# The second block's router stretch re-ordered, a 17th weight slot, and expert rows dealt in runs of 1 KB

## The chip, the cores and the metric

One core of one Trainium2 chip runs the whole program: two layers of a first transformer block, then two layers of a second one, on 256 tokens of width 1024 in float32. The metric is device time in microseconds. The kernel before took 1891.93 us (median of three runs, 1891.62 to 1892.55). TensorE (PE) does the matrix products, VectorE (DVE) and ScalarE (ACT) the rest; SyncE (SP) issues every transfer, and all of them go through one queue in order.

## The reference, cut to what matters

The first block is attention in three branches and a convolved feed-forward part; the change touches only the order of two casts in it. The second block ends with this:

```
x = layer_norm(ALPHA * x + mix, ln1_g, ln1_b)
g_idx = top 1 of softmax(x @ w_rg + b_rg)              # one of 4 groups
e_val, e_idx = top 2 of softmax(that group's 8 expert logits); e_val /= sum(e_val)
y[token] = sum over its 2 experts e of
           g_val * e_val * (silu(x @ w_g[e]) * (x @ w_u[e])) @ w_d[e]
ple = sigmoid(x @ w_ple_gate) * (p @ w_ple)
x = layer_norm(ALPHA * x + y + ple, ln2_g, ln2_b)
```

There are 32 experts; `w_g` and `w_u` are 1024x256 and `w_d` 256x1024 each, 1 MB apiece, so a layer reads 96 MB of expert weights. The first block's part that matters is `x = x + merged @ w_out`.

## The kernel before, in words

Everything is written out by hand, engine by engine: each engine's program is a list of instructions with waits on semaphores, and an engine that waits holds up all that stands behind it. The SP queue is such a list too.

**Ordinary weights** (`Stream`) come in chunks of 1 MB through three slots `raw`; ACT rounds a chunk to `w_hi` (line 232), DVE computes the rest `w_lo` (line 237), and PE does three products per tile (lines 278 to 280). A slot is loaded again when DVE is done with it. The output projection has four chunks: `wo00`, `wo10`, `wo01`, `wo11` (column half, then row half). The list of ACT and DVE says which chunk is cast between the turned tiles `mT0` and `mT1` of the merged branches: `wo10` before `mT1`, then `wo01` and `wo11` behind it. Both blocks have this piece.

**The router stretch** of the second block (lines 2600 to 2675 on PE, 3060 to 3134 on DVE): norm of token tile 0, PE turns it (`nTt0`), ACT and DVE copy a half each to `nT`; then PE does both column halves of `p @ w_ple` (`pl0`, `pl1`), the router's logits of tile 0 (line 2647), the turn and logits of tile 1. DVE picks group and experts; `selected` releases five small float32 products with a triangle and a matrix of ones (lines 2660 to 2664) that give each token's rank among its expert's tokens and each expert's count. DVE turns ranks into a 0/1 matrix `rows01` (line 2247).

**The experts** (`Experts`) go in 8 quads of 4 experts, up to 32 tokens each. For a quad, PE gathers the tokens by a product of `x` with `rows01` (line 2084, 16 matmuls that each run as two instructions), `hidden` multiplies by the four gates and then the four ups (line 2114), `turn`, `down` (line 2138), `give` sends the result back to the tokens (line 2155). In two quads the products with `w_ple_gate` stand between (line 2168). If an expert has more than 32 tokens, a loop for the rest runs at the end; all engines read that flag (`overflow`) just before it.

Expert weights need no cast. They go to a ring of 16 slots of 1 MB (`E_RING`), made of space that the attention has left, so the first loads wait for parts of the attention and of the output projection; from the 17th load on (`load_again`, issued at line 2041) a load waits until PE has used the chunk 16 places earlier. The order of loads is G0-3, U0-3, G4-7, U4-7, D0-3, G8-11 and so on.

The gather and the weights agree on how the 1024 features are dealt over 128 partitions. Before, partition `p` holds rows 8p to 8p+7 of a gate or up matrix, one run of 8 KB, and the gather takes every eighth column of `x`:

```
return rows.rearrange("(k p) c -> p k c", p=P) if kind == "D" else rows.rearrange("(p k) c -> p k c", p=P)
K.x[:, t, :].rearrange("p (q k) -> p k q", k=KD)[:, k, :], M.rows01[:, t, :],
```

The down matrices lie in two runs of 4 KB per partition, the feed-forward's `ffn_w_up` chunks of the first block in eight runs of 1 KB.

Of the kernel before, what the change touches and what calls it, by code (L numbers as in the profile page):

```python
# [71 lines left out]
E_RING = 16  # L72
# [898 lines left out]
def block_one(K, M, layer):  # L971
# [69 lines left out]
    with nc.Block() as block:  # L1041
# [234 lines left out]
        def _(act):  # L1276
# [103 lines left out]
            ST.hi_to(act, "wo10")  # L1380
# [51 lines left out]
        def _(dve):  # L1432
# [198 lines left out]
            ST.lo_to(dve, "wo10")  # L1631
# [111 lines left out]
class TwoTiles:  # L1743


    def __init__(self, K):
# [36 lines left out]
        self.nT = over("nT", [P, KD, S], "hT_hi")  # L1783
        self.y_hi = over("y_hi", [P, QB, D], "iqT", F32R)
        self.y_lo = over("y_lo", [P, QB, D], "hT_lo", F32R)
        self.xw = over("xw", [P, KD, QE * CAP], "hT_lo", off=4 * KB)
        self.acc = over("acc", [P, T, D], "tmp")
        extra = (over("e_p", [P, CHUNK], "p"), over("e_sqT", [P, CHUNK], "sqT"), over("e_pt", [P, CHUNK], "pt"),
# [20 lines left out]
        self.r32 = tile("r32", [P, T, N_E])  # L1809
# [11 lines left out]
        self.ang = tile("ang", [P, 4, T, ROT // 2])  # L1821


def rotation_tables(K, M):

    nc, A, sig, st = K.nc, K.A, K.sig, K.stat
    turn, magic = 2 * np.pi, 1.5 * 2.0 ** 23
    c1 = 6.28125
    c2 = float(np.float32(np.frombuffer(np.uint32(np.float32(turn - c1).view(np.uint32) & 0xFFFFF000).tobytes(),
                                        np.float32)[0]))  # L1830
    c3 = turn - c1 - c2
    with nc.Block() as block:

        @block.sync
        def _(sp):
            with nc.allow_non_contiguous_dma(reason="256 positions, one a partition and tile"):
                sp.dma_start(M.pos[:, :], A["positions_2"][0].rearrange("(t p) -> p t", p=P)).then_inc(sig["tables"], 16)
            sp.dma_start(M.inv[:, :], A["c_inv_freq"][0].partition_broadcast(P)).then_inc(sig["tables"], 16)
            sp.dma_start(M.causal[:, :, :], A["c_causal"]).then_inc(sig["tables"], 16)
            sp.dma_start(M.iota[:, 0:N_G], A["c_groups"][0].partition_broadcast(P)).then_inc(sig["tables"], 16)  # L1840
            sp.dma_start(M.iota[:, 4:12], A["c_experts"][0].partition_broadcast(P)).then_inc(sig["tables"], 16)
            sp.dma_start(M.tri[:, :], A["c_tri"]).then_inc(sig["tables"], 16)
            sp.dma_start(M.slots[:, :], A["c_slots"][0].partition_broadcast(P)).then_inc(sig["tables"], 16)

        @block.scalar
        def _(act):
            act.wait_ge(sig["angles"], 1)
            act.activation(M.rot[:, :, 8:16], M.ang[:, 0, :, :], ACT.Sin).then_inc(sig["sines"], 1)
            act.activation(M.rot[:, :, 0:8], M.ang[:, 2, :, :], ACT.Sin).then_inc(sig["sines"], 1)

        @block.vector
        def _(dve):
            link = Chain(dve, sig["dve_chain"])
            dve.wait_ge(sig["tables"], 112)
            link(dve.tensor_copy(st[:, 0:T], M.pos[:, :]))
# [130 lines left out]
class Experts:  # L1986
# [87 lines left out]
    def gather(self, pe, q, i=None):  # L2074
# [277 lines left out]
def block_two(K, M, layer):  # L2352
# [7 lines left out]
              ("pT", 3), ("nTt0", 0), ("pl0", 3), ("pl1", 2), ("nTt1", 0), ("rt", 1), ("rank", 0)]  # L2360
# [32 lines left out]
    def expert_source(kind, e):  # L2393
# [5 lines left out]
        return rows.rearrange("(k p) c -> p k c", p=P) if kind == "D" else rows.rearrange("(p k) c -> p k c", p=P)  # L2399
# [3 lines left out]
    with nc.Block() as block:  # L2403

        @block.sync
        def _(sp):

            for name in TWO_CHUNKS:
# [14 lines left out]
                if name == "bs1":  # L2423
# [3 lines left out]
                      .then_inc(sig["ple_rows"], 16)  # L2427
                if name == "wo10":
                    L.wait_filled(sp, "saT3")
                    E.load(sp, E.names[0], E.expert(E.names[0]))  # L2430
                if name == "wo01":
                    L.wait_filled(sp, "saS3")
                    E.load(sp, E.names[1], E.expert(E.names[1]))
                    L.wait_filled(sp, "yT")
                    L.wait_filled(sp, "saO3")
                    E.load(sp, E.names[2], E.expert(E.names[2]))
                if name == "wo11":
                    for n in E.names[3:5]:
# [5 lines left out]
            for n in E.names[5:7]:  # L2444
                E.load(sp, n, E.expert(n))
            for j, before in ((7, "wo01"), (8, "wo11"), (9, "wple")):
# [11 lines left out]
            with sp.If(E.overflow(sp) > 0):  # L2458
# [6 lines left out]
        def _(pe):  # L2465
# [166 lines left out]
            both("pT")  # L2632
            for c in range(2):
# [4 lines left out]
            def route_tile(t):  # L2638
# [5 lines left out]
                pe.wait_ge(sig["n_half"], t + 1)  # L2644
# [7 lines left out]
            route_tile(0)  # L2652
            transpose_tile(K, L, pe, K.x, "nTt1", 1, sig["n1_normed"])
            pe.wait_ge(sig["n_half"], 2)
            route_tile(1)
            pe.wait_ge(sig["selected"], 1)
            lot = L.claim(pe, "rank")
            tri, ones = M.tri[:, 0:P], M.tri[:, P:2 * P]
            out = K.ps[lot]
            pe.matmul(out[:, 0, 0:N_E], tri, M.r32[:, 0, :], start=True, stop=True)  # L2660
            pe.matmul(out[:, 0, N_E:2 * N_E], ones, M.r32[:, 0, :], start=True, stop=False)
            pe.matmul(out[:, 0, N_E:2 * N_E], tri, M.r32[:, 1, :], start=False, stop=True)
            pe.matmul(out[:, 1, 0:N_E], ones, M.r32[:, 0, :], start=True, stop=False)
            pe.matmul(out[:, 1, 0:N_E], ones, M.r32[:, 1, :], start=False, stop=True).then_inc(L.filled("rank"), 1)

            both("rt")
            E.gather(pe, 0)
            both("pl0")
            E.turn_rows(pe, 0)
            both("rank")  # L2670
            E.hidden(pe, 0, 0, 0)
            E.hidden(pe, 0, 0, 1)
            if QB == 1:
                E.gather(pe, 1)
            for q in range(NQ):
                for s in range(QB):
# [4 lines left out]
                    if s == 0 and q:  # L2681
                        E.give(pe, q - 1)
                    if n:
# [13 lines left out]
            with pe.If(E.overflow(pe) > 0):  # L2697
# [11 lines left out]
        def _(act):  # L2709
# [100 lines left out]
            ST.hi_to(act, "wo10")  # L2810
# [7 lines left out]
            def half_turned(t):  # L2818
                lot = L.wait_filled(act, f"nTt{t}")
                act.activation(M.nT[:, 0:4, t * P:(t + 1) * P], by_feature(K, lot)[:, 0:4, :], ACT.Copy)\  # L2820
                   .then_inc(sig["n_half"], 1)
# [5 lines left out]
            take("pl1", M.pl[:, 1, :, :], whole)  # L2827
# [3 lines left out]
            act.activation(M.r[:, 3, :, :], M.r[:, 3, :, :], ACT.Exp).then_inc(sig["expert_exps"], 1)  # L2831
            E.act_pieces(act, 0)
# [3 lines left out]
            for q in range(NQ):  # L2836
                for s in range(QB):
# [6 lines left out]
                    for c in range(2):  # L2844
                        if PLE_AT.get(c) == q:
                            E.second_sigmoid(act, c, 0)
                            E.second_sigmoid(act, c, 1)
                    E.out_hi(act, q, s)
            with act.If(E.overflow(act) > 0):
# [9 lines left out]
        def _(dve):  # L2859
# [182 lines left out]
            ST.lo_to(dve, "wo10")  # L3042
# [3 lines left out]

            def half_turned(t):
                lot = L.wait_filled(dve, f"nTt{t}")
                dve.tensor_copy(M.nT[:, 4:8, t * P:(t + 1) * P], by_feature(K, lot)[:, 4:8, :]).then_inc(L.drained(f"nTt{t}"), 1)
# [22 lines left out]
            half_turned(0)  # L3072
            norm_dve_of(K, dve, link, "n1", 1, M.ln_g, M.ln_b)
            half_turned(1)
# [15 lines left out]
            def top_of(cols, v):  # L3090
# [22 lines left out]
            tt(r32, hot.unsqueeze(3).to_broadcast([P, T, N_G, E_G]), by_group(two), ALU.mult)\  # L3113
                .then_inc(sig["selected"], 1)
# [4 lines left out]
            link(dve.tensor_reduce(st[:, 150:152], one, AX_X, ALU.add))  # L3119
            link(tt(st[:, 148:150], st[:, 148:150], st[:, 150:152], ALU.mult))  # L3120
            link(dve.reciprocal(st[:, 148:150], st[:, 148:150]))
            link(tt(one, one, st[:, 148:150].unsqueeze(2).to_broadcast([P, T, E_G]), ALU.mult))
            dve.wait_ge(sig["selected"], 1)
            link(tt(M.w32[:, :, :].rearrange("p t (g e) -> p t g e", g=N_G), r32, by_group(one), ALU.mult))

            lot = L.wait_filled(dve, "rank")
            link(tt(M.rank[:, :, :], K.ps[lot][:, 0, 0:T * N_E].rearrange("p (t e) -> p t e", t=T), M.r32[:, :, :], ALU.mult))
            dve.tensor_scalar(M.over_f[:, :], K.ps[lot][:, 1, 0:N_E], float(CAP), None, ALU.is_gt)\
                .then_inc(L.drained("rank"), 1)
            L.wait_drained(dve, "rank")  # L3130
            E.rows(dve, 0)
            E.weigh_rows(dve, 0)
            link(dve.tensor_reduce(st[:, 164:165], M.over_f[:, :], AX_X, ALU.max))
            dve.tensor_copy(M.over[:, 0:1], st[:, 164:165]).then_inc(sig["overflow"], 1)

            E.dve_pieces(dve, 0)
            E.row_weights(dve, 0)
            E.back(dve, 0)
            if QB == 1:
# [5 lines left out]
            for q in range(NQ):  # L3145
                for s in range(QB):
                    n = following(q, s)
                    more = n and n[1] == QB - 1 and n[0] + 1 < NQ
                    if more:
                        E.rows(dve, n[0] + 1)  # L3150
                    if s == 0 and q:
# [16 lines left out]
            with dve.If(E.overflow(dve) > 0):  # L3168
# [110 lines left out]
```

## Time and profile before

| | us |
|---|---|
| median of three runs | 1891.93 |
| the profiled execution | 1890.39 |
| its span | 1888.6 |
| first block, both layers | about 0 to 944 |
| second block, first layer's output projection to its end | about 1059 to 1372 |
| second block, second layer's output projection to its end | about 1569 to 1888 |

| engine | busy us | share of the span |
|---|---|---|
| PE | 1683.6 | 89% |
| PE weight load | 1338.8 | 71% |
| DVE | 1096.0 | 58% |
| ACT | 736.2 | 39% |

The shares are means over stages with different limits. The expert stretch of each second-block layer is where the DMA rows stand at their highest; elsewhere PE, or a chain through DVE and ACT, sets the pace. Matmuls overlap their weight loads, so a busy PE is not a PE at its peak.

### The profile page before, as it was taken

The page shows a single profiled execution, that of the slowest core. Times are in us where ns is not written, and L with a number is a line of the kernel's source. Part 1 is how long each engine was busy: PE and PEld are TensorE (multiplying, and loading weights), DVE is VectorE, ACT ScalarE, POOL GpSimd, SP SyncE. Part 2 cuts the span into 40 slices and gives each one's busy share as a digit, 9 for nine tenths or more (in the row PEclk, how much of TensorE's full clock was granted, in tenths as well). Part 3 has the DMA queues.
Part 4 walks back from the last instruction along what each step waited for, and adds up shares of the span by engine and source line. Part 5 has one row for each costly group of instructions (what it writes and reads, how often), then busy time and mean ns, then how long its engine had stood idle before and what let it go on. Part 6 is the DMA issues. An engine that isn't in the chain of part 4 may idle for free. (4 is left out here: it accounts for less than half of the span.)

```text
span 1888.6 us, 26443 instructions
## 1 busy us (share of the span) xinstructions
PE 1683.6 (89%) x10448; PEld 1338.8 (71%) x10448; DVE 1096.0 (58%) x1537; ACT 736.2 (39%) x964; POOL 0.2 (0%) x4
## 2 busy tenths in 40 slices
PE   6999889997999989996999979989669989898884
PEld 6877689996877789994877767555257767765541
DVE  5976677786866677783587561222345966412123
ACT  3556445543566445452456420101134564111010
POOL 0000000000000000000000000000000000000000
PEclk9999999998999999997999989989769999899997
DMA  7543355535543355535533679999555427699994
GB/s 230 180 158 106 123 187 187 182 134 194 185 159 112 123 179 180 198 134 152 173 129 129 240 300 375 420 418 422 237 173 177 153 94 309 257 417 421 419 419 170
DMA packets 172078, 422.69 MB, mean 224 GB/s; under 512 B 15824, under 2 KB 68408, under 8 KB 155320
## 3 DMA queue, kind: packets, MB, share of 16 engines
q1 hardware_dynamic: 171960, 421.07, 60.7%
q8 instruction: 80, 1.31, 0.3%
q14 instruction: 38, 0.31, 0.0%
HBM read 419.99 MB, written 1.05 MB: 223 GB/s over the span
## 5 line engine op out<-in xcount | busy, mean ns | idle before, releaser
L237 DVE TENSOR_TENSOR w_lo<-raw,w_hi 128x2048 fp32r<-128x2048 f32 (+3 forms) x196 | 436.1, 2231 | 149.6 <-ACT w_hi L232 148.9
L232 ACT ACTIVATE w_hi<-raw 128x2048 fp32r<-128x2048 f32 (+3 forms) x196 | 364.5, 1867 | 143.3 <-PE lot L280 126.4
L278 PE MATMUL lot<-one_hT_hi,w_hi 128*128 128x256 f32 x704 | 200.9, 285 | 5.1 <-DVE one_hT_lo L372 5.1
L279 PE MATMUL lot<-one_hT_lo,w_hi 128*128 128x256 f32 x704 | 200.7, 285 | 0.0
L280 PE MATMUL lot<-one_hT_hi,w_lo 128*128 128x256 f32 x704 | 200.6, 285 | 0.0
L278 PE MATMUL lot<-w_hi,two_hT_hi 128*128 128x512 f32 (+1 forms) x448 | 181.9, 406 | 18.0 <-DVE w_lo L237 16.7
L279 PE MATMUL lot<-w_lo,two_hT_hi 128*128 128x512 f32 (+1 forms) x448 | 177.2, 396 | 0.0
L280 PE MATMUL lot<-w_hi,two_hT_lo 128*128 128x512 f32 (+1 forms) x448 | 177.0, 395 | 0.0
L278 PE MATMUL lot<-w_hi,one_hT_hi 128*128 128x512 f32 (+2 forms) x384 | 150.7, 392 | 11.1 <-DVE w_lo L237 8.0
L280 PE MATMUL lot<-w_hi,one_hT_lo 128*128 128x512 f32 (+2 forms) x384 | 147.1, 383 | 0.0
L279 PE MATMUL lot<-w_lo,one_hT_hi 128*128 128x512 f32 (+2 forms) x384 | 146.8, 382 | 0.0
L278 PEld LDWEIGHTS lot<-one_hT_hi,w_hi 128*128 128x128 f32 x704 | 136.7, 194 | 6.4 <-issue 5.7
L279 PEld LDWEIGHTS lot<-one_hT_lo,w_hi 128*128 128x128 f32 x704 | 136.6, 194 | 0.7
L280 PEld LDWEIGHTS lot<-one_hT_hi,w_lo 128*128 128x128 f32 x704 | 136.6, 194 | 0.0
L2084 PEld LDWEIGHTS lot<-two_rows,x 128*128 128x128 f32 x512 | 123.3, 335 | 9.0 <-issue 9.0
L2084 PE MATMUL lot<-two_rows,x 128*128 128x128 f32 x512 | 126.3, 408 | 3.0 <-DVE two_rows L2247 3.0
L2208 DVE COPY two_xw<-lot 128x512 f32<-128x512 f32 x16 | 11.1, 692 | 181.6 <-PE lot L2084 181.6
L278 PEld LDWEIGHTS lot<-w_hi,two_hT_hi 128*128 128x128 f32 x448 | 87.3, 195 | 40.0 <-issue 20.6
L280 PEld LDWEIGHTS lot<-w_hi,two_hT_lo 128*128 128x128 f32 x448 | 87.2, 195 | 19.4
L1685 DVE SCALAR_TENSOR_TENSOR one_conv<-lot,one_cols,one_conv 128x255 f32<-128x255 f32 x160 | 66.2, 476 | 58.2 <-ACT one_conv L1400 55.7
L279 PEld LDWEIGHTS lot<-w_lo,two_hT_hi 128*128 128x128 f32 x448 | 87.5, 195 | 17.1
L278 PEld LDWEIGHTS lot<-w_hi,one_hT_hi 128*128 128x128 f32 x384 | 73.6, 192 | 29.1 <-issue 10.4
(440 smaller groups left out, 3188.6 us busy)
## 6 DMA issues: line engine op xcount, KB each, us to landing
raw<-w_in SPq DMA_DIRECT2D x78, 1024.0 KB, 5.0
raw<-ffn_w_up SPq DMA_DIRECT2D x44, 1024.0 KB, 5.1
raw<-ffn_w_down SPq DMA_DIRECT2D x22, 1024.0 KB, 5.0
raw<-w_out SPq DMA_DIRECT2D x16, 1024.0 KB, 6.2
raw<-w_exp_up SPq DMA_DIRECT2D x16, 1024.0 KB, 21.8
e_hi<-w_exp_up SPq DMA_DIRECT2D x14, 1024.0 KB, 21.6
e_lo<-w_exp_up SPq DMA_DIRECT2D x14, 1024.0 KB, 22.8
raw<-w_exp_gate SPq DMA_DIRECT2D x12, 1024.0 KB, 18.1
```

What stands on the lines that cost most here:

```text
L232: act.activation(K.hi[:, r, 0:n], self.raw(name)[:, 0:n], ACT.Copy).then_inc(K.sig["hi_ready"], 1)
L237: dve.tensor_tensor(K.lo[:, r, 0:n], self.raw(name)[:, 0:n], K.hi[:, r, 0:n].bitcast(F32), ALU.subtract).then_inc(K.sig["lo_ready"], 1)
L278: pe.matmul(out, a[0], b[0], start=start, stop=False)
L279: pe.matmul(out, a[0], b[1], start=False, stop=False)
L280: return pe.matmul(out, a[1], b[0], start=False, stop=stop)
L1685: last = dve.scalar_tensor_tensor(dst, src, w, dst, ALU.mult, ALU.add)
L2084: last = pe.matmul(K.ps[1][:, lot - 2, kk * QE * CAP:(kk + 1) * QE * CAP], K.x[:, t, :].rearrange("p (q k) -> p k q", k=KD)[:, k, :], M.ro ...
L2208: dve.tensor_copy(dst, src).then_inc(self.L.drained(f"X{q}.{j}"), 1)
```

## The change

1. Gate and up rows are dealt as the down rows are: partition `p` holds rows p, 128+p, ..., eight runs of 1 KB instead of one of 8 KB. The gather then takes 128 neighbouring columns of `x` per matmul.
2. A 17th slot `e_spare` of its own space; the first expert load goes there, at `wo00`, and every later load moves one slot on.
3. `wo01` is cast before `mT1`, in both blocks.
4. Router stretch: logits of tile 0 come first, the `w_ple` products go one half behind them and one half behind the logits of tile 1; ACT copies the whole of `nTt0`; the rank products use float32r operands (`tri_r`, `r32`), three before the gather and the two counts (`count`) behind it; DVE forms ranks and `rows01` before it normalises the expert weights.
5. Each engine reads the overflow flag in the last quad, and not behind it.

```diff
-E_RING = 16
+E_RING = 17
-            ST.hi_to(act, "wo10")
+            ST.hi_to(act, "wo01")
             act_hi(K, L, act, "mT1", flat(M.hT_hi[:, 4:8, :]))
...
-            ST.lo_to(dve, "wo10")
+            ST.lo_to(dve, "wo01")
...
-        extra = (over("e_p", [P, CHUNK], "p"), ...
+        extra = (tile("e_spare", [P, CHUNK]), over("e_p", [P, CHUNK], "p"), ...
...
-                                     K.x[:, t, :].rearrange("p (q k) -> p k q", k=KD)[:, k, :], M.rows01[:, t, :],
+                                     K.x[:, t, k * P:(k + 1) * P], M.rows01[:, t, :],
...
-        return rows.rearrange("(k p) c -> p k c", p=P) if kind == "D" else rows.rearrange("(p k) c -> p k c", p=P)
+        return rows.rearrange("(k p) c -> p k c", p=P)
...
+                if name == "wo00":
+                    E.load(sp, E.names[0], E.expert(E.names[0]))
...
-            for j, before in ((10, "wo01"), (12, "wo11"), (14, "wple")):
+            for j, before in ((11, "wo01"), (13, "wo11"), (15, "wple")):
...
             route_tile(0)
+            both("pT")
+            second_products(0)
             transpose_tile(K, L, pe, K.x, "nTt1", 1, sig["n1_normed"])
             route_tile(1)
+            second_products(1)
             pe.wait_ge(sig["selected"], 1)
...
+                    if q == NQ - 1:
+                        more_rounds = E.overflow(dve)
...
-            with dve.If(E.overflow(dve) > 0):
+            with dve.If(more_rounds > 0):
```

On SP, at the second block's output projection, where the first expert loads stand between the `w_out` chunks. Before:

```order
L2412 DMA raw<-w_out 128x4x512
L2442 ISA
L2442 DMA two_ln_g<-ln_g 128x1024
L2442 DMA two_ln_b<-ln_b 128x1024
L2412 ISA
L2412 DMA raw<-w_out 128x4x512
L2041 ISA
L2041 DMA two_e_p<-w_exp_gate 128x2048
L2412 ISA
L2412 DMA raw<-w_out 128x4x512
```

The same place now:

```order
L2415 DMA raw<-w_out 128x4x512
L2044 ISA
L2044 DMA two_e_spare<-w_exp_gate 128x8x256
L2447 ISA
L2447 DMA two_ln_g<-ln_g 128x1024
L2447 DMA two_ln_b<-ln_b 128x1024
L2415 ISA
L2415 DMA raw<-w_out 128x4x512
L2044 ISA
L2044 DMA two_e_p<-w_exp_gate 128x8x256
```

One load of 1 MB more stands ahead of the second `w_out` chunk, and each gate load has eight runs per partition (`8x256`) where it had one (`2048`).

On PE, from the last product with `w_ple` to the first gate (`two_r` is the 0/1 choice of experts, `two_rows` the 0/1 matrix of the gather). Before:

```order
L280 MATMUL lot<-w_hi,two_pT_lo 128x512
L2647 MATMUL lot<-two_w_route,two_nT 128x36 x8
L884 MATMUL lot<-ident,x 128x128 x8
L2647 MATMUL lot<-two_w_route,two_nT 128x36 x8
L2660 MATMUL lot<-two_r_149,two_tri 128x32
L2661 MATMUL lot<-two_r_149,two_tri 128x32
L2662 MATMUL lot<-two_r_149,two_tri 128x32
L2663 MATMUL lot<-two_r_149,two_tri 128x32
L2664 MATMUL lot<-two_r_149,two_tri 128x32
L2084 MATMUL lot<-two_rows_140,x 128x128 x16
L2096 MATMUL lot<-ident,two_wrows 128x128 x2
L2114 MATMUL lot<-two_e_p,two_xw 32x256
```

Now, from the last product with `w_ple`:

```order
L280 MATMUL lot<-w_hi,two_pT_lo 128x512
L2669 MATMUL lot<-two_r_150,two_tri_r 128x32
L2670 MATMUL lot<-two_r_150,two_tri_r 128x32
L2671 MATMUL lot<-two_r_150,two_tri_r 128x32
L2087 MATMUL lot<-two_rows_141,x 128x128 x16
L2679 MATMUL lot<-two_r_150,two_tri_r 128x32
L2680 MATMUL lot<-two_r_150,two_tri_r 128x32
L2099 MATMUL lot<-ident,two_wrows 128x128 x2
L2117 MATMUL lot<-two_e_spare,two_xw 32x256
```

The router's products have left the place behind `w_ple` (they stand ahead of it and in the middle of it), and three rank products instead of five stand ahead of the gather.

On ACT, in the first block between the merged tiles' casts (`one_hT_hi`), before:

```order
L364 ACTIVATE one_hT_hi<-lot 128x1024
L232 ACTIVATE w_hi<-raw 128x2048
L364 ACTIVATE one_hT_hi<-lot 128x1024
L232 ACTIVATE w_hi<-raw 128x2048 x2
L1383 ACT_TABLE_LOAD
```

And now:

```order
L364 ACTIVATE one_hT_hi<-lot 128x1024
L232 ACTIVATE w_hi<-raw 128x2048 x2
L364 ACTIVATE one_hT_hi<-lot 128x1024
L232 ACTIVATE w_hi<-raw 128x2048
L1383 ACT_TABLE_LOAD
```

The cast of `wo01` has moved ahead of the second merged tile; the second block and DVE read the same way.

## Rows read from the trace of the kernel before

**Rows 1.** Page, bytes moved in 40 equal slices of the span

```profile
GB/s 230 180 158 106 123 187 187 182 134 194 185 159 112 123 179 180 198 134 152 173 129 129 240 300 375 420 418 422 237 173 177 153 94 309 257 417 421 419 419 170
```

**Rows 2.** Windows: busy per engine, clock, DMA share, GB/s; second block, both layers

```profile
1569.00:1609.00 40.00, 37.89 (x176) 30.51 (x174) 26.42 (x28) 16.94 (x13) 0.00 (x0) 1.00 1.00 399
1609.00:1614.00 5.00, 4.84 (x24) 3.63 (x23) 4.91 (x6) 0.60 (x1) 0.00 (x0) 1.00 0.15 26
1614.00:1634.00 20.00, 12.83 (x75) 11.59 (x74) 11.25 (x46) 4.45 (x7) 0.00 (x0) 0.74 0.98 409
1634.00:1646.00 12.00, 11.28 (x115) 9.90 (x117) 2.11 (x5) 1.88 (x2) 0.00 (x0) 0.86 0.03 13
1646.00:1861.00 215.00, 187.82 (x1543) 118.45 (x1534) 46.41 (x81) 24.92 (x38) 0.00 (x0) 0.95 1.00 411
...
1099.00:1105.00 6.00, 5.82 (x29) 4.30 (x28) 5.89 (x8) 0.69 (x2) 0.00 (x0) 1.00 0.15 46
1125.00:1137.00 12.00, 11.28 (x118) 9.83 (x120) 2.11 (x5) 1.88 (x2) 0.00 (x0) 0.85 0.02 8
1137.00:1351.00 214.00, 189.21 (x1536) 119.15 (x1528) 45.62 (x79) 24.93 (x38) 0.00 (x0) 0.94 1.01 413
```

**Rows 3.** Chain that ended last: start us, us, what; second layer

```profile
1628.86 0.64 PE lot L2660 x2
...
1632.72 7.89 PE lot L2084 x32
...
1641.54 7.11 PE lot L2114 x128
...
1825.14 25.69 DMA e_lo<-w_exp_down
...
1871.99 0.33 DVE two_acc L2302
...
1873.39 1.30 DVE stat L803 x2
```

**Rows 4.** SP in order of time: start us, us of the issue, what

```profile
1599.50 13.59 SPq L2041 DMA_DIRECT2D raw<-w_exp_gate  x2
...
1618.96 0.39 SPq L2041 DMA_DIRECT2D e_lo<-w_exp_up  x1
...
1645.19 0.38 SPq L2041 DMA_DIRECT2D two_e_p<-w_exp_down  x1
...
1752.21 8.97 SPq L2041 DMA_DIRECT2D two_e_pr<-w_ple_gate  x1
```

**Rows 5.** Windows in bursts of 1 KB (twice), 8 KB and 4 KB runs

```profile
284.00:287.00 3.00, 3.00 (x17) 2.55 (x16) 0.12 (x1) 2.20 (x5) 0.00 (x0) 1.00 1.03 373
336.00:338.00 2.00, 2.00 (x10) 1.66 (x9) 0.23 (x1) 2.00 (x5) 0.00 (x0) 1.00 1.03 351
1655.00:1660.00 5.00, 4.17 (x59) 3.30 (x62) 1.02 (x2) 0.00 (x0) 0.00 (x0) 1.00 1.03 429
1340.00:1344.00 4.00, 2.60 (x16) 0.76 (x20) 0.00 (x0) 0.00 (x0) 0.00 (x0) 0.54 1.02 409
```

**Rows 6.** DMA issues: what, count, KB each, median us to landing

```profile
raw<-ffn_w_up SPq DMA_DIRECT2D x44, 1024.0 KB, 5.1
raw<-ffn_w_down SPq DMA_DIRECT2D x22, 1024.0 KB, 5.0
```

**Rows 7.** Chain, router products on neighbouring columns, tile 0

```profile
1618.50 1.71 PE lot L2647 x16
```

**Rows 8.** PE in order of time; in brackets idle before and releaser

```profile
644.03 0.77 PE L278 MATMUL lot<-w_hi,one_hT_hi 128*128 128x512 f32 x1 [2.57 <-DVE w_lo L237]
644.60 0.63 PE L279 MATMUL lot<-w_lo,one_hT_hi 128*128 128x512 f32 x1
645.03 0.63 PE L280 MATMUL lot<-w_hi,one_hT_lo 128*128 128x512 f32 x1
...
1597.29 0.47 PE L278 MATMUL lot<-w_hi,two_hT_hi 128*128 128x512 f32 x1 [2.11 <-DVE w_lo L237]
```

More of the change, by code:

```diff
@@ L1821, in __init__ @@
         self.ang = tile("ang", [P, 4, T, ROT // 2])
+        self.tri_r = tile("tri_r", [P, 2 * P], F32R)
 def rotation_tables(K, M):
@@ L2443, in _ @@
             sp.wait_ge(sig["merged"], 4)
-            for n in E.names[5:7]:
+            for n in E.names[6:8]:
                 E.load(sp, n, E.expert(n))
-            for j, before in ((7, "wo01"), (8, "wo11"), (9, "wple")):
+            for j, before in ((8, "wo01"), (9, "wo11"), (10, "wple")):
                 sp.wait_ge(sig["lo_ready"], ST.ready[before])
                 E.load(sp, E.names[j], E.expert(E.names[j]))
-            for j, before in ((10, "wo01"), (12, "wo11"), (14, "wple")):
+            for j, before in ((11, "wo01"), (13, "wo11"), (15, "wple")):
                 ST.wait_used(sp, before)
@@ L2457, in _ @@
                 E.load_again(sp, name)
-            with sp.If(E.overflow(sp) > 0):
+            more = E.overflow(sp)
+            with sp.If(more > 0):
                 E.filled(sp, f"Y{NQ - 1}.{QB - 1}")
@@ L2631, in _, with second_products @@
             out_part(1, 1, 1).then_inc(L.filled("wot1"), 1)
-            both("pT")
-            for c in range(2):
+            def second_products(c):
                 lot = L.claim(pe, f"pl{c}")
@@ L2652, in _ @@
             route_tile(0)
+            both("pT")
+            second_products(0)
             transpose_tile(K, L, pe, K.x, "nTt1", 1, sig["n1_normed"])
-            pe.wait_ge(sig["n_half"], 2)
             route_tile(1)
+            second_products(1)
             pe.wait_ge(sig["selected"], 1)
[L2657 to L2664, printed above, removed]
+            L.claim(pe, "rank")
+            tri, ones = M.tri_r[:, 0:P], M.tri_r[:, P:2 * P]
+            out = K.ps[L.use["rank"][0]]
+            pe.matmul(out[:, 0, 0:N_E], tri, M.r32_r[:, 0, :], start=True, stop=True)
+            pe.matmul(out[:, 0, N_E:2 * N_E], ones, M.r32_r[:, 0, :], start=True, stop=False)
+            pe.matmul(out[:, 0, N_E:2 * N_E], tri, M.r32_r[:, 1, :], start=False, stop=True)\
+              .then_inc(L.filled("rank"), 1)
             both("rt")
             E.gather(pe, 0)
+            both("rank")
+            L.claim(pe, "count")
+            out = K.ps[L.use["count"][0]]
+            pe.matmul(out[:, 1, 0:N_E], ones, M.r32_r[:, 0, :], start=True, stop=False)
+            pe.matmul(out[:, 1, 0:N_E], ones, M.r32_r[:, 1, :], start=False, stop=True).then_inc(L.filled("count"), 1)
             both("pl0")
             E.turn_rows(pe, 0)
-            both("rank")
             E.hidden(pe, 0, 0, 0)
@@ L2674, in _ @@
                 E.gather(pe, 1)
+            both("count")
             for q in range(NQ):
@@ L2682, in _ @@
                         E.give(pe, q - 1)
+                    if q == NQ - 1:
+                        more_rounds = E.overflow(pe)
                     if n:
@@ L2696, in _ @@
             E.give(pe, NQ - 1)
-            with pe.If(E.overflow(pe) > 0):
+            with pe.If(more_rounds > 0):
                 with pe.Fori(0, (S // CAP - 1) * NQ) as i:
@@ L2809, in _ @@
             act_hi(K, L, act, "mT0", flat(M.hT_hi[:, 0:4, :]))
-            ST.hi_to(act, "wo10")
+            ST.hi_to(act, "wo01")
             act_hi(K, L, act, "mT1", flat(M.hT_hi[:, 4:8, :]))
@@ L2847, in _ @@
                             E.second_sigmoid(act, c, 1)
+                    if q == NQ - 1:
+                        more_rounds = E.overflow(act)
                     E.out_hi(act, q, s)
-            with act.If(E.overflow(act) > 0):
+            with act.If(more_rounds > 0):
                 with act.Fori(0, (S // CAP - 1) * NQ) as i:
@@ L3041, in _ @@
             merge_s(1, 1)
-            ST.lo_to(dve, "wo10")
+            ST.lo_to(dve, "wo01")
             dve_lo(K, L, dve, "mT1", flat(M.hT_lo[:, 4:8, :]), flat(M.hT_hi[:, 4:8, :]))
@@ L3122, in _ @@
             link(tt(one, one, st[:, 148:150].unsqueeze(2).to_broadcast([P, T, E_G]), ALU.mult))
[L3123 to L3131, printed above, removed]
+            link(tt(M.w32[:, :, :].rearrange("p t (g e) -> p t g e", g=N_G),
+                    M.r32_r[:, :, :].bitcast(F32).rearrange("p t (g e) -> p t g e", g=N_G), by_group(one), ALU.mult))
             E.weigh_rows(dve, 0)
-            link(dve.tensor_reduce(st[:, 164:165], M.over_f[:, :], AX_X, ALU.max))
-            dve.tensor_copy(M.over[:, 0:1], st[:, 164:165]).then_inc(sig["overflow"], 1)
             E.dve_pieces(dve, 0)
```

53 lines of the change are left out of this document (34 added, 19 removed).

## The prediction

> **What bounds the kernel now.** I read the page's bytes per slice first, then windows over the second block's stages, then the chain, the SP queue and the bursts. The bytes [rows 1] stand near 420 GB/s in two places only, the two expert stretches; elsewhere the queue has room. The windows of the second layer [rows 2] show the expert stretch from the first reload on: 215 us with DMA share 1.00 at 411 GB/s, while PE is busy 187.82 us of it; the first layer reads 214 us, 1.01 and 189.21. So in that stretch the queue sets the end and PE has some 25 us of slack: what saves PE work there gains nothing, what makes a load longer counts in full. The reader is to see, too, that the queue is full before it (share 1.00 and 0.98) and stands nearly still in two gaps. At 1609 to 1614 the share is 0.15, 4.25 us idle; at 1634 to 1646 it is 0.03, 11.6 us; at 1614 to 1634 it lacks 0.4. That is 16.3 us, and the first layer's 5.1 and 11.8 make 16.9: 33.2 us in both, in which a queue that sets the end moved nothing. The SP rows [rows 4] tell why. The first gap is a load that waited 13.59 us from 1599.50, for a slot that `w_ple`'s casts hold. The second is the full ring: its last free slot is filled by the issue at 1618.96, and the next load goes out at 1645.19, when the first gates are done with theirs. The chain [rows 3] has the steps before that: ranks at 1628.86, gather 1632.72 for 7.89, first gates 1641.54. Its other end is the last load's landing at 1850.8 (1825.14 + 25.69) and the tail on DVE.
>
> **Runs of 1 KB.** Every gate and up load changes, 64 a layer, 128 in all, and all travel on a queue that is full. Bursts of the same shape, 1 MB in eight runs of 1 KB, are in the first block [rows 5]: 373 GB/s in one, 351 in the other, with the share at 1.03; runs of 8 KB give 429 at the same share, so the engines are equally full and move less. A load of 1.0486 MB takes 2.811 us at 373 and 2.444 at 429: 0.367 us more, times 128 = **+47 us**. With 351 it is 0.54 and +69. The low end is the landing times [rows 6]: 5.1 us for `ffn_w_up` and 5.0 for `ffn_w_down`, 0.1 a load, +13; but those loads are mostly alone, and their 5 us hold a start that a full queue overlaps. I take 47, the longer burst.
>
> Weighed against a page: the Trainium skill, "DMA: Bandwidth & Descriptors", in Specifications, puts the smallest transfer for the full rate at 512 B, by which this term is nothing; 373 against 429 [rows 5] does not agree. The same page, "Why small descriptors are slow", has a fixed overhead of about 3 cycles per packet of 32-byte beats: 35/32 for 1 KB against 259/256 for 8 KB, 8%, an estimate of 0.2 us a load and some +25 for this term. The sentences around this paragraph go by the rows.
>
> **The idle gaps.** Three edits act on them: the 17th slot, the earlier first load, and the router stretch. How much work the queue has from 1569 until the first reload: 40 + 0.75 + 19.6 + 0.4 = 60.7 us (windows times share, [rows 2]). Now the first 16 expert loads cost 16 x 0.367 = 5.9 more and a 17th, a down load at 409 GB/s [rows 5], 2.56: 69.1 us, until 1638.1 if the queue never rests. It nearly does not rest. The load that waited for `w_ple` is now two loads further on, so the queue reaches that wait near 1615, after the casts' release at about 1613; the last two preloads wait for the second half of the `w_ple` products, which I put near 1623.5, and by then the queue has work to about 1629.
>
> The first reload now comes earlier than 1645.2: half of the `w_ple` products no longer stands ahead of the logits, 2.8 us (six products of 0.47 for one row half, [rows 8]); the wait for an output chunk in front of the stretch shrinks by 0.6; three rank products stand where five did, 1.7; normalising the expert weights stands behind `rows01`, 0.3; and the gather is quicker. On neighbouring columns 16 instructions of the router take 1.71 us [rows 7], so 32 need 3.4, against 7.89; or 6.9 where TensorE has the lower of its two clocks, 1.2 GHz, as it is here now (mean granted clock 0.86 from 1634 to 1646, 0.74 in the 20 us ahead, [rows 2]). That is 1.0 to 4.4; all together 6.4 to 9.8, so the reload goes out between 1635.4 and 1638.8 and its bytes a microsecond later, about when the queue runs dry at 1638.1. Of 16.3 us about 2 remain; over both layers **-29 us**, with -33 (nothing left) and -20 (the 1.2 GHz gather and a gap at `w_ple`) as ends. What is late next is the queue itself: a stretch of 215 us becomes 215 + 48 x 0.367 - 2.56 = 230, and starts about 7 us earlier.
>
> The gather runs 16 times; some 4 us saved in each is 64 us of PE in two layers. All but the first of a layer lie beside the full queue: nothing. If the cover is gone (R1), PE still has its 25 us in each stretch, so it is nothing there too.
>
> **`wo01` ahead of `mT1`.** In the first block PE waits 2.57 us at 644.03 for the casts of an output chunk [rows 8], and the products behind it start 0.43 us apart, twice the 0.23 or so of the products ahead of the wait: the idle engine has lost its higher clock. The chunk is now cast one tile earlier, and `wo10`, which PE needs later, behind. Here PE and DVE set the pace, so it counts: 2.57 and about 1 of the slow products, a layer, **-7 us** in two (-5.1 if the slow stretch stays; -8.5 if more of it goes). The change adds the wait of `mT1`'s cast for `wo01`'s landing, with `merge` behind it on DVE; in the first block `wo01` has been in its slot for long. In the second block the same wait is 2.11 us at 1597.29; there one load of 1 MB more and slower ones stand ahead of the chunks, `wo11` lands near 1595 by my sum instead of 1591, and most of the wait comes back as one for `wo11`. The 0.6 that I leave of it is in the gaps' sum. `wo10` lands some 2.8 us later, ahead of its casts still, so nothing.
>
> **The overflow flag.** At the end DVE ends a product at 1872.32 (1871.99 + 0.33) and goes on at 1873.39 [rows 3]: 1.07 us with the flag's read between. Read earlier, half of it goes, 0.5 a layer: **-1 us** (0 to -2).
>
> **The sum.** 47 - 29 - 7 - 1 = +10 on the profiled execution's 1890.39 (span 1888.6 and 1.8 around it): 1900.4. The median of the runs is 1.5 above that execution, so the forecast is **1902 us**; for the likeliest case alone I would say 1892 to 1928 (53 or 69 for the runs of 1 KB take it up, -33 for the gaps takes it down).
>
> **The rivals.**
>
> R1, the runs of 1 KB cost little in a long full stretch: 13 instead of 47. For it: landing times nearly equal [rows 6], and the bursts are only 2 to 3 us long and may hold a start. Against it: the share of 1.03 in them says that the engines are full. Then 13 - 29 - 7 - 1 = -24: 1868, **faster**; at nothing at all 1855. It decides from about 0.29 us a load: below that the three gains are larger than the loss. Chance 0.17, with the half-way case of 0.2 to 0.28 us a load in it (1881 to 1890).
>
> R2, the gaps do not close: the first gather stays near 7 us at the lower clock, the reload stays near 1643, and the queue, which the 17th load fills no longer than to 1638, rests again. Then a layer gains the first gap and little of the second, -6 to -10 in both: 47 - 8 - 7 - 1 = +31: 1923, slower. For it: the clock of 0.74 and 0.86 where the gather stands [rows 2]. Against it: three of the four steps ahead of the gather do not hang on the clock. Chance 0.15.
>
> R3, the queue is held by the number of runs: SP's issues stall (one took 8.97 us at 1752.21, [rows 4]), eight times as many runs fill what the queue can hold, fewer loads are in flight and each pays a part of its start, say 0.5 us: 128 x 0.5 = +64 in place of 47, and the preloads reach the slots late: gaps half kept, -15. 64 - 15 - 7 - 1 = +41: 1933, slower. Against it: the burst at 373 was not starved, and down loads in twice as many runs flow at 409. Chance 0.08.
>
> **How the numbers follow.** The forecast has 0.60, R1 0.17, R2 0.15, R3 0.08. A measurement of this kernel can tell 0.2%, 3.8 us, from no change: 1888.1 to 1895.7. R1 is nearly all on the fast side (0.16); of the forecast's 0.60, 0.03 falls below that band and 0.13 into it; the rest, 0.44, and R2 and R3 are slower, as is none of R1. Faster 0.19, same 0.14, slower 0.67. The range starts at 1884, which leaves out the clear form of R1, and ends at 1930, which takes in R2 and leaves out R3: under 0.2 outside.
>
> **What would show it.** Right: in the expert stretches share 1.00 still, but some 385 GB/s instead of 411 to 413, and about 230 us from the first reload to the last landing; no slices at 0.15 and 0.03 before it; gather at 3.4 to 4 us for 32 instructions and PE waiting longer for weights; no wait of 2.57 in the first block. Wrong: 405 GB/s or more in that stretch (R1); a gap of over 5 us before the first reload (R2); a share well under 1 with SP stalled in issues (R3).

## The result and the profile after

The changed kernel took 1910.75 us (median of four runs, 1908.81 to 1914.07) beside 1891.89 for the kernel before: a ratio of 1.0101, 95% interval 1.0083 to 1.0118. It is slower, by 18.9 us where 10 were forecast; the range of 1884 to 1930 holds it. The profiled execution has a span of 1907.0 us, 18.4 more than before.

The page's bytes moved, of the changed kernel, in 40 equal slices, answer to [rows 1]:

```profile
GB/s 241 183 155 90 144 197 198 180 84 233 189 133 133 143 177 182 192 78 209 136 156 87 358 325 376 380 375 371 183 213 143 166 73 353 342 376 380 376 372 185
```

The high stretches stand at 371 to 380 where they stood at 417 to 422. The windows answer to [rows 2] (per engine busy us and count, then granted clock, DMA share, GB/s); the last row is the first layer:

```profile
1616.00:1624.00 8.00, 7.22 (x43) 5.93 (x43) 7.77 (x12) 1.23 (x2) 0.00 (x0) 1.00 0.59 176
1624.00:1644.00 20.00, 15.79 (x103) 13.85 (x105) 9.47 (x43) 6.12 (x8) 0.00 (x0) 0.83 1.09 364
1644.00:1649.00 5.00, 5.00 (x100) 3.62 (x92) 0.80 (x3) 0.00 (x0) 0.00 (x0) 1.00 0.45 138
1649.00:1867.00 218.00, 162.88 (x1472) 92.53 (x1464) 44.39 (x78) 23.61 (x36) 0.00 (x0) 0.87 1.07 379
1127.00:1345.00 218.00, 163.72 (x1472) 93.37 (x1463) 44.48 (x78) 23.62 (x36) 0.00 (x0) 0.87 1.07 378
```

The expert stretch moves 379 GB/s instead of 411 with the share still full: runs of 1 KB are slower, as the largest term said. PE is busy 162.88 us instead of 187.82, 25 us saved for nothing. The gaps are smaller but not closed: 8 x 0.41 + 5 x 0.55 = 6.0 us in a layer, where there were 16.3. The gather's group over the whole kernel, before and now, has the same 512 instructions (busy, mean ns of one, idle before); two fences, one for each kernel:

```profile
L2084 PE MATMUL lot<-two_rows,x 128*128 128x128 f32 x512 | 126.3, 408 | 3.0 <-DVE two_rows L2247 3.0
```

```profile
L2087 PE MATMUL lot<-two_rows,x 128*128 128x128 f32 x512 | 66.3, 292 | 1.9 <-DVE two_rows L2250 1.9
```

To compare the runs I cut a layer at three points: the issue of its first output chunk on SP, the first reload, and the landing of the last load that the chain waits for. That landing is the chain's last DMA piece (1850.83 before, 1869.92 now). It is the fifth from the end; four more down loads land in the 10 us behind it, the last at 1860.85 before and 1880.07 now, while PE works on earlier ones. Before, in SP's rows (start, us of the issue, what), and now:

```profile
1059.35 0.37 SPq L2412 DMA_DIRECT2D raw<-w_out  x1
...
1568.43 0.37 SPq L2412 DMA_DIRECT2D raw<-w_out  x1
```

```profile
1049.60 0.37 SPq L2415 DMA_DIRECT2D raw<-w_out  x1
...
1571.66 0.37 SPq L2415 DMA_DIRECT2D raw<-w_out  x1
...
1583.91 4.70 SPq L2044 DMA_DIRECT2D two_e_pt<-w_exp_gate  x1
...
1588.80 3.46 SPq L2415 DMA_DIRECT2D raw<-w_out  x1
...
1646.60 0.38 SPq L2044 DMA_DIRECT2D two_e_spare<-w_exp_down  x1
...
1682.91 9.58 SPq L2044 DMA_DIRECT2D two_e_p<-w_exp_gate  x1
```

The part ahead of the first chunk is 9.75 us shorter, the first layer of the second block 12.98 longer (522.06 against 509.08), the second layer to the span's end 15.17 longer. The next table splits the second layer; the projection's end is the start of PE's last product with `w_out`, from the first chunk's issue. Each row is read from one profiled execution. The kernels with 17 slots have one load less behind the first reload than the two with 16 (before and e3).

| kernel | median us | projection's end | first chunk to reload | reload to that landing | to the end |
|---|---|---|---|---|---|
| before | 1891.89 | 43.75 | 76.76 | 205.64 | 37.77 |
| changed | 1910.75 | 47.97 | 74.94 | 223.32 | 37.08 |
| 8 KB throughout (e1) | 1869.97 | 43.38 | 71.71 | 203.04 | 38.75 |
| runs of 2 KB (e2) | 1888.69 | 45.73 | 74.47 | 211.92 | 37.43 |
| before, dealing alone (e3) | 1927.78 | 43.77 | 74.88 | 226.84 | 38.01 |
| first load at `wo10` (e5) | 1903.87 | 43.33 | 68.91 | 223.46 | 38.74 |
| output chunks first (e6) | 1908.74 | 41.48 | 70.67 | 224.55 | 38.98 |
| first quad 1 KB, rest 8 KB (e7) | 1872.19 | 46.77 | 72.37 | 203.10 | 38.62 |
| e7, first load at `wo10` (e8) | 1867.38 | 43.04 | 68.75 | 203.13 | 38.67 |

The cast of the output chunk that comes late in the changed kernel (`wo11`, on ACT), then PE around it and the first gather (start, us; in brackets idle before and releaser):

```profile
1600.82 1.91 ACT L232 ACTIVATE w_hi<-raw 128x2048 fp32r<-128x2048 f32 x1 [4.57 <-DMA raw<-w_out]
```

```profile
1600.81 0.40 PE L280 MATMUL lot<-w_hi,two_hT_lo 128*128 128x512 f32 x1
1605.11 0.79 PE L278 MATMUL lot<-w_hi,two_hT_hi 128*128 128x512 f32 x1 [3.90 <-DVE w_lo L237]
1605.70 0.63 PE L279 MATMUL lot<-w_lo,two_hT_hi 128*128 128x512 f32 x1
1606.13 0.63 PE L280 MATMUL lot<-w_hi,two_hT_lo 128*128 128x512 f32 x1
...
1610.38 0.40 PE L278 MATMUL lot<-w_hi,two_hT_hi 128*128 128x512 f32 x1
...
1635.81 6.32 PE L2087 MATMUL lot<-two_rows,x 128*128 128x128 f32 x32 [0.96 <-DVE two_rows L2250]
```

Where PE waited 2.11 us for `wo01` [rows 8], it now waits 3.90 for `wo11`, and 12 products behind the wait start 0.43 us apart until 1610.38 (granted clock 0.50 from 1604 to 1610), so the projection ends 4.2 us later. The gather takes 6.32 us, near the upper of its two bounds.

### The profile page after: what moved, and what is told of

Same layout as the page of the kernel before. It is cut to its first block and busy times, and to the rows that moved or that the text cites. A ratio compares the mean times of both kernels' runs of the same rounds, so it can differ in the third digit from the quotient of the medians.

```text
span 1907.0 us, 26420 instructions
## 1 busy us (share of the span) xinstructions
PE 1641.9 (86%) x10438; PEld 1286.2 (67%) x10438; DVE 1094.3 (57%) x1536; ACT 737.3 (39%) x964; POOL 0.2 (0%) x4
## 2 busy tenths in 40 slices
DMA packets 286766, 422.69 MB, mean 222 GB/s; under 512 B 15824, under 2 KB 199480, under 8 KB 286392
## 5 line engine op out<-in xcount | busy, mean ns | idle before, releaser
L279 PEld LDWEIGHTS lot<-w_lo,two_hT_hi 128*128 128x128 f32 x448 | 88.7, 198 | 17.7
L2237 DVE TENSOR_TENSOR two_y_lo<-lot,two_y_hi 128x1024 fp32r<-128x1024 f32 x16 | 19.6, 1225 | 125.4 <-ACT two_y_hi L2232 125.4
L2117 PE MATMUL lot<-two_e_gates,two_xw 128*32 128x256 f32 x320 | 65.7, 448 | 25.1 <-DMA raw<-w_exp_gate 16.1
```

Of the source, the lines that this page charges most:

```text
L279: pe.matmul(out, a[0], b[1], start=False, stop=False)
L2117: last = pe.matmul(K.ps[0][j * CAP:(j + 1) * CAP, lot, half * D_E:(half + 1) * D_E], M.xw[:, k, rows], w[j][:, k, :], start=k == 0, stop=k ...
L2237: dve.tensor_tensor(self.M.y_lo[:, s, :], flat(self.K.ps[2][:, :, :]), self.M.y_hi[:, s, :].bitcast(F32), ALU.subtract).then_inc(self.L.dr ...
```

## The experiments

Two theories stood against each other at first: A, the runs of 1 KB cost about 0.42 us a load and also make an output chunk late; B, they cost little, and the new order is at fault.

**e1, gate and up rows in runs of 8 KB again.**

```diff
-                                     K.x[:, t, k * P:(k + 1) * P], M.rows01[:, t, :],
+                                     K.x[:, t, :].rearrange("p (q k) -> p k q", k=KD)[:, k, :], M.rows01[:, t, :],
...
-        return rows.rearrange("(k p) c -> p k c", p=P)
+        return rows.rearrange("(k p) c -> p k c", p=P) if kind == "D" else rows.rearrange("(p k) c -> p k c", p=P)
```

> The changed kernel with gate and up rows dealt as before (one run of 8 KB) and the strided gather; all else of the change kept. Theory A (runs of 1 KB cost about 0.42 us a load on the full queue, and they make the last output chunk late, which costs some 4 us a layer ahead of the reload): first reload to last landing falls from 223 to about 203 us, the layer's wait for the last output chunk shrinks from 3.9 to about 2, and the time is 1868 to 1873 us, some 20 faster than the kernel before. Theory B (the runs cost little; the re-ordered router stretch and the extra load in front of the output chunks are what made it slow): the time stays above 1895, the wait of 3.9 us stays.

1869.97 us, ratio 0.9877 (0.9854 to 0.9901). The window of the expert stretch:

```profile
1627.00:1825.00 198.00, 177.78 (x1488) 115.19 (x1477) 44.39 (x78) 23.59 (x36) 0.00 (x0) 0.97 1.02 418
```

418 GB/s, and 203.04 us from reload to the chain's last landing; PE waits 1.61 us for `wo11`. Theory A holds: the dealing alone turns a gain of 1.2% into a loss of 1.0%. Over 48 loads the stretches differ by 20.28 us: 0.42 a load. The reload comes 5.05 us earlier than before although its gather still takes 7.90.

**e2, runs of 2 KB, gather of every second column.**

```diff
-        sp.dma_start(dst.rearrange("p (k c) -> p k c", k=self.parts[name[0]]),
+        sp.dma_start(dst.rearrange("p (k c) -> p k c", k=self.parts[name[0]] // 2 if name[0] in "GU" else self.parts[name[0]]),
...
-                                     K.x[:, t, k * P:(k + 1) * P], M.rows01[:, t, :],
+                                     K.x[:, t, :].rearrange("p (a q k) -> p a k q", q=P, k=2)[:, k // 2, k % 2, :], M.rows01[:, t, :],
...
-        return rows.rearrange("(k p) c -> p k c", p=P)
+        return rows.rearrange("(k p) c -> p k c", p=P) if kind == "D" else rows.rearrange("(a p k) c -> p a (k c)", p=P, k=2)
```

> The changed kernel with gate and up rows dealt so that a partition holds four runs of 2 KB, and a gather that takes every second column. If the cost goes with the number of runs (0.42 us for 7 runs more, 0.06 a run), 2 KB costs 0.18 a load, 0.24 less than 1 KB: 128 loads give 31 us, and about 1878 us with the earlier output chunk. If it were a cost of not reading one block of 8 KB (rows of a page or a bank), 2 KB would cost nearly what 1 KB does: above 1900. The gather at a stride of two shows how its 32 instructions go between 3.8 us (neighbouring) and 7.8 us (every eighth).

1888.69 us (1880.16 to 1895.31), ratio 0.9965 (0.9946 to 0.9983), slower than the 1878 expected. The stretch is what was expected:

```profile
1646.00:1853.00 207.00, 162.00 (x1484) 92.61 (x1476) 44.38 (x78) 23.62 (x36) 0.00 (x0) 0.89 1.04 400
```

(211.92 - 203.04) / 48 = 0.185 us a load for three runs more a partition, 0.42 for seven: 0.06 each in both. The cost goes with the number of runs. What was missed lies ahead of the reload: 74.47, nearly as late as with 1 KB. The expectation counted all 128 loads, but 32 of them stand ahead of the reload, which PE's chain releases, so that quicker ones only let the queue rest longer; the 96 in the two stretches at 0.24 make 23 us, and the medians differ by 22. The profiled execution is the slowest of the seven, 6.6 us above their median, and in it the chunk is late (45.73); whether it is late in the others one profile can't tell. The gather's mean is 300 ns an instruction over the kernel, beside 292 on neighbouring columns and 409 on every eighth.

**e3, the dealing alone on the kernel before** (the diff of e1, reversed).

> The kernel before with only the dealing in runs of 1 KB and the gather on neighbouring columns. Theory A: 48 loads a layer behind the first reload at 0.42 make 20 us, the 16 ahead of it lie in the idle gaps, the output chunk comes 1 to 3 us later, the quicker gather gives 1 to 4 back: 19 to 21 us a layer, 1930 to 1934 us. Theory B: under 1905 us.

1927.78 us, ratio 1.0188 (1.0163 to 1.0213); a little under what was expected. The reload comes 1.9 us earlier by the gather, and 21.2 us go in the stretch, 0.44 a load. Its projection ends at 43.77, as before: runs of 1 KB alone do not make the chunk late.

**e4, `wo01` ahead of `mT1` in the first block alone.**

```diff
-            ST.hi_to(act, "wo10")
+            ST.hi_to(act, "wo01")
...
-            ST.lo_to(dve, "wo10")
+            ST.lo_to(dve, "wo01")
```

> The kernel before with wo01 cast ahead of mT1 in the first block only. The prediction gave 7 us for it; by the two traces the stretch from the branch's end to the norm is 4.4 us shorter a layer, so 8 to 9: 1883 to 1885 us. If the casts ahead only move the wait to wo10, nothing: 1890 to 1892.

1884.72 us, ratio 0.9958 (0.9943 to 0.9973): 8.7 us. In the trace of before, PE turns the last branch at 637.66 and the projected tile at 656.63, 18.97 us; here it is 14.59, 4.4 a layer; before, then here:

```profile
637.66 1.04 PE L1242 MATMUL lot<-ident,one_tmp 128*128 128x128 f32 x8
656.63 1.03 PE L884 MATMUL lot<-ident,one_tmp 128*128 128x128 f32 x8
```

```profile
633.67 1.04 PE L1242 MATMUL lot<-ident,one_tmp 128*128 128x128 f32 x8
648.26 1.03 PE L884 MATMUL lot<-ident,one_tmp 128*128 128x128 f32 x8
```

The next runs ask why the projection ends late: theory A has the loads in front of the chunk at fault, theory C the new order of the casts or the clock. e1 has the extra load and no delay, e3 the slow loads and no delay.

**e5, the first expert load back at `wo10`**, one place later; slots and dealing as changed.

```diff
-                if name == "wo00":
-                    E.load(sp, E.names[0], E.expert(E.names[0]))
                 if name == "wo10":
...
-                    E.load(sp, E.names[1], E.expert(E.names[1]))
+                    E.load(sp, E.names[0], E.expert(E.names[0]))
...
```

> The changed kernel, but the first expert load goes out at wo10 again, as before the change, and the later ones one place back, so that no more expert loads stand ahead of an output chunk than before; still 17 slots and runs of 1 KB. Theory A (the extra load and the slower ones together make the last output chunk late): from the first output chunk's issue the output projection ends after 43.4 to 45 us instead of 48.0, PE's wait for that chunk falls from 3.9 to about 2 us or less, the first reload comes after 70.5 to 72.5 us instead of 74.9, and as the queue has only about 6 us a layer left to be filled there, the time is 1900 to 1906. Theory C (casts in the new order or the clock make the projection late, not the loads): it still ends after 47 us or more, the time stays at 1908 to 1913.

1903.87 us (1901.87 to 1906.75), ratio 1.0060 (1.0038 to 1.0082): below all runs of the changed kernel. The wait on PE, and the window that was full of gaps:

```profile
1600.47 0.50 PE L278 MATMUL lot<-w_hi,two_hT_hi 128*128 128x512 f32 x1 [1.62 <-DVE w_lo L237]
...
1611.00:1637.00 26.00, 21.00 (x160) 17.76 (x162) 16.09 (x52) 6.62 (x10) 0.00 (x0) 0.93 1.10 358
```

The projection ends at 43.33, the reload goes out 6.0 us earlier than in the changed kernel (earlier than expected, too), and the queue does not rest in between. Of the 6.0, 4.6 are the projection's end and 1.2 the gather, 5.14 us at granted clock 0.72 instead of 6.32 at 0.57. So one load more ahead of the output chunks, with slow loads around it, made the chunk late: theory A, not C. The landings of `wo11`, counted from the first chunk's issue, split it: 25.0 us before, 26.9 with the extra load alone (e1), 26.6 with the slow loads alone (e3), 29.1 with both, and 26.9 here.

**e6, all four output chunks ahead of every expert load** (the loads of `wo00`, `wo10` and `wo01` go out behind `wo11`).

```diff
...
                 if name == "wo11":
-                    for n in E.names[4:6]:
+                    for n in E.names[0:5]:
                         E.load(sp, n, E.expert(n))
...
```

> The changed kernel with all four output chunks ahead of every expert load. Theory A: the wait for the last chunk falls to 1.6 us or less and the first reload comes 4 us earlier or more, but the queue now rests while the third and fourth chunk wait for their slots, some 8 us a layer, and the queue sets the end: no gain, 1908 to 1920. If the end went with the first reload instead of with the queue's work, it would be 8 us faster, 1902.

1908.74 us, ratio 1.0083 (1.0064 to 1.0101). PE waits for no chunk, the projection ends at 41.48, and the gain is gone again: the queue rests while the third chunk waits for its slot,

```profile
1582.00:1586.00 4.00, 4.00 (x24) 3.37 (x23) 3.96 (x5) 1.67 (x2) 0.00 (x0) 1.00 0.32 112
```

2.7 us here, not the 8 expected. The reload is no better than e5's, at 70.67 against 68.91; the gather took 1.4 of those 1.8 us (6.58, at granted clock 0.56). What counts is the queue's work, full up to the reload in both: from the first chunk to the chain's last landing e6 takes 295.2 us and e5 292.4, longer by about the rest.

**e7 and e8, the first quad in runs of 1 KB and the others in runs of 8 KB**, e8 with the first load at `wo10` as in e5.

```diff
...
+                    dealt = K.x[:, t, k * P:(k + 1) * P] if q == 0 else K.x[:, t, :].rearrange("p (q k) -> p k q", k=KD)[:, k, :]
...
+        if kind == "D" or (isinstance(e, int) and e < QE):
+            return rows.rearrange("(k p) c -> p k c", p=P)
+        return rows.rearrange("(p k) c -> p k c", p=P)
...
```

> The changed kernel with the first quad's eight gate and up matrices in runs of 1 KB and its gather on neighbouring columns, and the other seven quads in runs of 8 KB with the strided gather. The slow loads (8 x 0.42 = 3.4 us) lie ahead of the first reload, where the queue with runs of 8 KB throughout still rests some 9 us a layer; the first gather takes about 6.3 instead of 7.9 us. Theory A: reload to last landing stays at 203 us, the reload comes 1 to 1.6 us earlier, 1865 to 1870 us, at most 3 a layer faster than 8 KB throughout (1870.0). If the four early gate loads make the last output chunk late again, that is lost: 1869 to 1875.

> The first quad in runs of 1 KB, the others in runs of 8 KB, and the first expert load back at wo10. Theory A: the output projection ends after about 42 to 43.4 us, the reload comes 1 to 3 us a layer earlier than with 8 KB throughout, and the queue has work until then: 1864 to 1869 us. If what stands ahead of the reload is the queue's own work by then, no difference to the same kernel with the load at wo00.

e7 took 1872.19 us (0.9887, 0.9867 to 0.9907), as expected for a late chunk, e8 1867.38 (0.9871, 0.9849 to 0.9893). PE's wait for the chunk in e7, and then in e8:

```profile
1589.32 0.51 PE L278 MATMUL lot<-w_hi,two_hT_hi 128*128 128x512 f32 x1 [3.77 <-DVE w_lo L237]
```

```profile
1583.77 0.50 PE L278 MATMUL lot<-w_hi,two_hT_hi 128*128 128x512 f32 x1 [1.37 <-DVE w_lo L237]
```

The late chunk is there with the load at `wo00` and gone with it at `wo10`, once more. Both stretches are at 203.1.

**e9 to e11, the versions that beat both kernels, and the overflow flag.** e9 is e1 with the load at `wo10`, e10 is e8 again, e11 is e8 with PE, ACT and DVE reading the flag at the end:

```diff
-                    if q == NQ - 1:
-                        more_rounds = E.overflow(dve)
...
-            with dve.If(more_rounds > 0):
+            with dve.If(E.overflow(dve) > 0):
...
```

> The changed kernel with runs of 8 KB throughout, the strided gather, and the first expert load back at wo10. Its first gather takes some 7.9 us where the mixed kernel's took 5.3, so the first reload comes after 70.5 to 71.5 us instead of 68.75; if that, and not the queue's own work, sets when the stretch starts, it is 3 to 5 us slower over both layers than the mixed kernel of the same call. If the queue's work sets it, the two are equal within 1 us.

> The kernel with the first quad in runs of 1 KB, the others in runs of 8 KB and the first expert load at wo10, once more, beside the two others of this call: 1864 to 1870 us, 22 to 28 below the kernel before.

> The same mixed kernel, but PE, ACT and DVE read the overflow flag behind the last quad, as before the change. The prediction gave the earlier read 1 us over both layers (0 to 2): so 1 us slower than the same kernel with the early read. If the read is hidden behind other waits: equal; from the last load's landing to the end of the program the trace would read 38.7 us in both.

e9 took 1867.00 us (0.9859, 0.9842 to 0.9877), e10 1862.35 (0.9842, 0.9826 to 0.9857), e11 1865.10 (0.9857, 0.9840 to 0.9874) beside 1891.65. The medians stand in the order expected, e10 under its range of 1864 to 1870 and e11 2.8 above e10 where 1 was expected, but the intervals overlap: that the mixed dealing beats 8 KB throughout, and what the flag is worth in the whole, is not settled. The chain at the end shows the flag's place, in e10 and then in e11:

```profile
1850.02 1.32 DVE two_acc L2306 x2
1851.46 1.30 DVE stat L803 x2
```

```profile
1846.20 0.33 DVE two_acc L2306
1846.83 0.39 issue
1847.62 1.30 DVE stat L803 x2
```

1.09 us from the last product to the norm with the flag between, 0.12 without. Counted from the chain's last landing to the end less of it is left: 39.31 us in e11, 38.91 in e10, 38.67 in e8. The profile of e10, its slowest run, also shows the chunk's wait at 3.2 us and the reload at 72.22 where e8, the same kernel, had 1.4 and 68.75: the chunk sits so close to its need that single runs fall on either side, and one profile alone would not have carried the verdict on it. The runs of e5 and of the changed kernel do, as they do not overlap; the intervals of e7 and e8 do overlap. Behind the 3.2 us the clock stayed up (granted 1.00 from 1585.4 to 1592), so the slow products do not follow every such wait.

## Why the prediction was right, and where it was off

The direction, the bound and the likeliest case were right; of 18.9 us, 10 were forecast. Step by step:

**What bounds the stretch.** Right: share full, GB/s down, 25 us of PE saved without effect.

**Runs of 1 KB.** Right in kind, a little small as a size: 0.42 us a load (changed against e1) where the burst of [rows 5] gave 0.367. In the second layer, reload to the chain's last landing grew by 17.7 us; 48 x 0.367 - 2.56 had made it 15.1. That is 2.6 a layer, some 5 of the 9 that are missing. The low end of 0.1, from [rows 6], was not the price: those loads land after 5 us each, where a full queue moves one in 2.4 to 2.8, so their landing times say little of a full queue. The Trainium skill, "DMA: Bandwidth & Descriptors", "Why small descriptors are slow", charges a fixed number of cycles per packet. The law agrees, as 2 KB and 1 KB give the same 0.06 us a run; its 3 cycles, by which 1 KB was estimated at 0.2 us a load, give half of what was measured. R1 fell with that.

**The idle gaps.** This is the step that failed. The first reload was to go out 6.4 to 9.8 us earlier; it went out 1.8 earlier. The sum of the router stretch was sound: with 8 KB and the old gather's pace it is 5.05 earlier (e1), and 7.85 in e5. The prediction left a gain of 0.6 of the 2.11 us wait, so a wait of 1.5 for `wo11`. It had the shift of that chunk's landing right (4 us, by one more load and slower ones; measured 4.1), but counted it from 1591, where the trace of before has the landing at 1593.4 (issued at 1582.70, 10.7 us to landing). Later by these 2.4 us, the chunk made PE wait 3.90, a loss of 1.8, and the products behind the wait ran at the lower clock until 1610.38, 2.4 us more. The same text had priced that second cost in the first block and not here. Together 4.2 us late instead of 0.6 early, 4.8 a layer. As the gaps end where the reload begins, 6.0 us of rest stayed in the changed kernel; with the chunk in time (e5) none, and 1903.87 us. The place of that one load thus cost 6.9 us by the medians. The reload came where R2 had it (near 1643, if the 3.2 us between the two first chunks' issues are taken off), but in the main for another cause: R2 blamed the gather, and the gather's 6.32 us lay within its bounds. Its sign of 3.4 to 4 us did not come, though: the shortest first gather of a second layer is e5's, 5.14.

**`wo01` in the first block.** 8.7 us (e4) for 7: the stretch behind the wait cost 1.8 a layer, not 1. These 1.7 us gave back a part of what the runs and the gaps had missed, and to that extent the total is closer than its terms.

**The flag.** 0.97 in the chain's last step for 0.5, of which 0.4 to 0.6 is left at the end, and too small to see in the median. Two readings in the text were wrong without harm. The landing at 1850.8 is not that of the last load but of the fifth from the end; both sides of the comparison take the same one, and to the true last landing the stretch grew as much, 17.8 us. The other has the right result by a wrong working: half of the `w_ple` products is 12 products 0.23 us apart, 2.8 us, not six of 0.47.

**The rivals' signs.** R3 said that SP would stall: it does, 9.58 us in one issue. The share did not fall, though, so the stall had no price of its own in the stretch. Ahead of the reload it goes with the late chunk: SP was still busy for 4.70 us with the load in front, began to issue `wo11` 17.1 us after the first chunk instead of 14.3, and needed 3.46 us for it. In e1 and e3 the issue begins at 14.3, and the chunk still lands 1.9 and 1.6 us late; these two make 3.5 of the 4.1, so SP's late start can add about 0.6 at most if the two delays add up, which no run separates.

## What to carry to other kernels

Where a queue is full, price a layout by its number of runs, from a burst of the same shape in the same trace, before counting what it saves on an engine that has slack; here the quicker gather gained nothing beside the full queue. An early prefetch into a queue in order is paid by the load behind it that somebody waits for: read that load's landing from the trace, and add to its wait the slow products that can follow an idle TensorE. They followed waits of 2.57 and 3.90 us here, and not one of 2.11 nor the 3.2 us of e10. With that one load a place later (e5) the queue no longer rested; what the extra slot is worth by itself no run shows.

## What the runs showed of the hardware

The page counts 286766 packets for the changed kernel and 172078 before; the difference is 128 loads x 128 partitions x 7, so each run travels as a packet of its own. The cost of a run was linear over what was tried: 0.185 us a load for 3 more runs in each of 128 partitions, 0.42 for 7; 418, 400 and 379 GB/s over a stretch in which the down loads stayed at 4 KB. With runs of 1 KB the median from issue to landing of expert loads is about half that of before, while the queue stays full; the first row is of before, the second of the changed kernel (KB each, median us to landing):

```profile
e_hi<-w_exp_up SPq DMA_DIRECT2D x14, 1024.0 KB, 21.6
```

```profile
e_hi<-w_exp_up SPq DMA_DIRECT2D x10, 1024.0 KB, 11.7
```

So SP is held back earlier, with fewer loads in flight, as a limit on runs in the queue would do it; these rows do not show the limit itself. The gather's weights read at a stride of two columns cost nearly what neighbouring ones do (300 against 292 ns), at a stride of eight 409; these means are over the whole kernel and mix both levels of the clock.
